# A third mixer whose up-projections from the latents go from float32 products to three products of rounded parts, and whose value products take two heads' columns

## The edit

- The weights of the up-projections come as three blocks (queries 256 x 768, keys 256 x 512, values 256 x 512) instead of two, and are split into upper (ScalarE, `round_up`) and lower part (VectorE, `up_rest`). Both scaled latents are split as well (`round_latent`, `latent_rest`).
- TensorE takes each of the three projections as three products of those parts.
- ScalarE rounds the second half of the output projection's weights a quarter at a time between the copies of the queries, and loads the table for the exponential after the copies of the values.
- A value product takes the 128 value columns of a pair of heads instead of the 64 of its own; the head's own 64 rows are read from the PSUM bank.

```diff
-                                "values": [(V4[:, n, h * HD:(h + 1) * HD], n * P, (n + 1) * P, qt * P, n == 0, n == 3)
+                                "values": [(V4[:, n, h // 2 * P:h // 2 * P + P], n * P, (n + 1) * P, qt * P, n == 0, n == 3)
...
+        UP_AT, UP_WIDTH = (0, 1536, 2560, 3584), (768, 512, 512)
+        up_upper = (Vr[:, 0:1536], OTlr[:, 1024:2048], Hlr[:, 0:1024])
+        latent_upper = (workr[:, 1024:1536], workr[:, 0:1024])
+        latent_full = (slice(0, 512), slice(512, 1536))
...
+            def split_parts(i, n):
+                pe.wait_ge(part_lower_made, 29 + i + 1)
+                pe.wait_ge(lo_tile, HI_TILES["latents"] + n + 1)
+                (wu, wl), (xu, xl) = up_parts(i), latent_parts(n)
+                return (xu, wu), (xu, wl), (xl, wu)
...
-                        for k in range(2):
-                            last = mm(PS[ml_q[j].b][0:96, m * T:(m + 1) * T], qu[:, k, h * 96:(h + 1) * 96],
-                                      QL[:, k, :], k == 0, k == 1)
+                        for n, (x, w) in enumerate(split_parts(0, 0)):
+                            for k in range(2):
+                                last = mm(PS[ml_q[j].b][0:96, m * T:(m + 1) * T], w[:, k, h * 96:(h + 1) * 96],
+                                          x[:, k, :], n == 0 and k == 0, n == 2 and k == 1)
...
-                for k in range(2):
-                    last = mm(PS[ml_k[j].b][:, :], ku[:, k, j * P:(j + 1) * P], KV[:, k, :], k == 0, k == 1)
+                for n, (x, w) in enumerate(split_parts(1, 1)):
+                    for k in range(2):
+                        last = mm(PS[ml_k[j].b][:, :], w[:, k, j * P:(j + 1) * P], x[:, k, :], n == 0 and k == 0, n == 2 and k == 1)
...
+            for j in range(4):
+                ml_v[j].open(pe)
+                for n, (x, w) in enumerate(split_parts(2, 1)):
+                    for k in range(2):
+                        last = mm(PS[ml_v[j].b][:, :], x[:, k, j * P:(j + 1) * P], w[:, k, :], n == 0 and k == 0, n == 2 and k == 1)
...
             latent_roots(0, 2)
+            ml_w[3].loaded(act)
+            round_up(0)
+            round_up(1)
             ml_kr.filled(act)
             copy(scr[0:96, 1536:2048], PS[ml_kr.b][0:96, :]).then_inc(ml_kr.bank.free, 1)
             latent_roots(1, 4)
+            round_up(2)
+            round_latent(0)
...
-            round_out(1)
-            act.activation(warm[:], C("ones")[:, 0:1], ACT.Exp)
+            round_latent(1)
             for j in range(4):
                 ml_q[j].filled(act)
                 copy(Fl[0:96, j * 512:(j + 1) * 512], PS[ml_q[j].b][0:96, :]).then_inc(ml_q[j].bank.free, 1)
+                round_out(1, (j,))
...
                 copy(V[:, n * 512:(n + 1) * 512], PS[ml_v[n].b][:, :]).then_inc(ml_v[n].bank.free, 1)
+            act.activation(warm[:], C("ones")[:, 0:1], ACT.Exp)
...
+            def up_rest(i):
+                ve.wait_ge(part_upper_made, 29 + i + 1)
+                tt(up_weights(i), up_weights(i, False), up_upper[i].bitcast(F32), ALU.subtract).then_inc(part_lower_made, 1)
+            def latent_rest(n):
+                ve.wait_ge(hi_tile, HI_TILES["latents"] + n + 1)
+                tt(scrr[:, latent_full[n]], scr[:, latent_full[n]], latent_upper[n].bitcast(F32), ALU.subtract).then_inc(lo_tile, 1)
...
             ve.tensor_copy(Fl[64:96, 2048:6144].rearrange("p (h t) -> p h t", h=8),
                            scr[64:96, 1536:2048].unsqueeze(1).to_broadcast([32, 8, 512])).then_inc(rope_done, 1)
             turned[0] += 1
+            latent_rest(1)
+            up_rest(2)
             for j in range(4):
                 turn(F[0:96, 2 * j:2 * j + 2, :], ml_qr[j], mc[0:96, 2144:2400], mc[0:96, 2400:2656], 2, 96)
```

More of the change, by code:

```diff
@@ L546, in build @@
         ml_ctx.freed_by = (h_tile, 2 * KT, 0)
-        ml_w = [Chunk(ring) for _ in range(3)] + [Chunk(ring, dmas=2)]
+        ml_w = [Chunk(ring) for _ in range(3)] + [Chunk(ring, dmas=3)]
         ml_pool = [J(0), J(1)]
@@ L724, in build @@
         FFN_NORM = (1, 3, 4)
-        HI_TILES = {0: 0, 1: KT, 2: 2 * KT, 3: 3 * KT, "mix": 4 * KT, 4: 6 * KT, 5: 7 * KT}
+        HI_TILES = {0: 0, 1: KT, 2: 2 * KT, 3: 3 * KT, "mix": 4 * KT, "latents": 6 * KT, 4: 6 * KT + 2, 5: 7 * KT + 2}
         CAUSAL_TURN = [(256, 0), (0, 128), (128, 256)]
@@ L781, in mla_specs @@
                                 "turn": [(n * P, n * P) for n in range(4)],
-                                "values": [(V4[:, n, h * HD:(h + 1) * HD], n * P, (n + 1) * P, qt * P, n == 0, n == 3)
+                                "values": [(V4[:, n, h // 2 * P:h // 2 * P + P], n * P, (n + 1) * P, qt * P, n == 0, n == 3)
                                            for n in range(4)],
                                 "rows": [(0, 512, 0)], "width": 512, "out": h, "first": qt == 0, "last": qt == 1,
-                                "factor": None, "scale": MLA_SCALE, "mask": None})
+                                "factor": None, "lands": (h % 2) * HD, "scale": MLA_SCALE, "mask": None})
             return out
@@ L879, in build, with up_weights, up_parts, latent_parts @@
         MIX_HALVES = (24, 26, 28)
+        UP_AT, UP_WIDTH = (0, 1536, 2560, 3584), (768, 512, 512)
+        up_upper = (Vr[:, 0:1536], OTlr[:, 1024:2048], Hlr[:, 0:1024])
+        latent_upper = (workr[:, 1024:1536], workr[:, 0:1024])
+        latent_full = (slice(0, 512), slice(512, 1536))
+        def up_weights(i, rounded=True):
+            return (wringr if rounded else wring)[:, ml_w[3].slot, UP_AT[i]:UP_AT[i + 1]]
+        def up_parts(i):
+            return tuple(w.rearrange("p (k n) -> p k n", k=2) for w in (up_upper[i], up_weights(i)))
+        def latent_parts(n):
+            return tuple(x.rearrange("p (k t) -> p k t", k=2) for x in (latent_upper[n], scrr[:, latent_full[n]]))
         def quarter_weights(c, q, rounded=True):
@@ L1040, in _ @@
             load(ml_w[3], a["q_up_2"][0])
-            src = a["kv_up_2"][0].rearrange("(k p) n -> p k n", p=P)
-            sp.dma_start(wring[:, ml_w[3].slot, 1536:3584].rearrange("p (k n) -> p k n", k=2),
-                         src).then_inc(ml_w[3].sem, 16)
+            for o, name in ((1536, "k_up"), (2560, "v_up")):
+                sp.dma_start(wring[:, ml_w[3].slot, o:o + 1024].rearrange("p (k n) -> p k n", k=2),
+                             a[name].rearrange("(k p) n -> p k n", p=P)).then_inc(ml_w[3].sem, 16)
             for c, h in zip(ml_out, range(2)):
@@ L1705, in _ @@
                                           Fl[0:96, (j - 1) * 512:j * 512]))
-            pe.wait_ge(lat_ready, 2)
             for j in range(4):
                 ml_k[j].open(pe)
-                for k in range(2):
-                    last = mm(PS[ml_k[j].b][:, :], ku[:, k, j * P:(j + 1) * P], KV[:, k, :], k == 0, k == 1)
+                for n, (x, w) in enumerate(split_parts(1, 1)):
+                    for k in range(2):
+                        last = mm(PS[ml_k[j].b][:, :], w[:, k, j * P:(j + 1) * P], x[:, k, :], n == 0 and k == 0, n == 2 and k == 1)
                 fill(ml_k[j], last)
[L1712 to L1716, removed]
+            for j in range(4):
[3 more added lines that the diff above has]
+                        last = mm(PS[ml_v[j].b][:, :], x[:, k, j * P:(j + 1) * P], w[:, k, :], n == 0 and k == 0, n == 2 and k == 1)
+                fill(ml_v[j], last)
             pe.wait_ge(rope_done, 6)
@@ L2247, in units @@
                             act.activation(H[:, h, :], PS[o[h].b][:, 0:T], ACT.Square).then_inc(sq_ready, 1)
-                        copy(dst, PS[o[h].b][0:dst.shape[0], 0:T]).then_inc(head_upper if part else o[h].bank.free, 1)
+                        lands = specs[i - 3].get("lands", 0)
+                        copy(dst, PS[o[h].b][lands:lands + dst.shape[0], 0:T]).then_inc(
+                            head_upper if part else o[h].bank.free, 1)
             def condition(f):
@@ L2426, in round_mix, with round_out, round_up, round_latent @@
                     copy(upper, w).then_inc(part_upper_made, 1)
[L2428 to L2432, removed]
-                    copy(ml_part(c, q), quarter_weights(ml_out[c], q, False)).then_inc(out_upper, 1)
+            def round_out(c, parts=range(4)):
+                if 0 in parts:
+                    ml_out[c].loaded(act)
+                    ml_hi[c].room(act)
+                for q in parts:
+                    copy(ml_part(c, q), quarter_weights(ml_out[c], q, False)).then_inc(out_upper, 1)
+            def round_up(i):
+                copy(up_upper[i], up_weights(i, False)).then_inc(part_upper_made, 1)
+            def round_latent(n):
+                act.wait_ge(lat_ready, n + 1)
+                copy(latent_upper[n], scr[:, latent_full[n]]).then_inc(hi_tile, 1)
             def latent(n):
@@ L3308, in out_rest, with latent_reciprocal, latent_scale @@
                        ALU.subtract).then_inc(out_lower, 1)
-            def latent_scale(n, groups, parts, gain, filled):
```

(16 more changed lines are left out.)

## The computation

```python
def mla_queries(q_lat, q_norm, q_up, ang):
    q = (rms_norm_2(q_lat, q_norm) @ q_up).reshape(b, n, MLA_HEADS, QK_NOPE + QK_ROPE)
    ...
def mla_keys_values(kv_in, kv_norm, kv_up, ang):
    kv_lat, k_rope = kv_in[..., :KV_LORA], kv_in[..., KV_LORA:]
    kv = (rms_norm_2(kv_lat, kv_norm) @ kv_up).reshape(b, n, MLA_HEADS, QK_NOPE + V_HEAD)
    k_nope, v = kv[..., :QK_NOPE], kv[..., QK_NOPE:]
    ...
def attend(q, k, v):
    s = jnp.einsum('bqhd,bkhd->bhqk', q, k).astype(jnp.float32)
    p = jax.nn.softmax(s, axis=-1).astype(v.dtype)
    return jnp.einsum('bhqk,bkhd->bqhd', p, v)
...
o_l = attend(q_l, concatenate([k_c, k_l]), concatenate([v_c, v_l]))
y_l = concatenate([multiscale_pool(...), o_l]) @ out_w
```

## Where the time went without the edit

| | before |
|---|---|
| median of 3 runs | 2307.47 us (2305.44 to 2316.72) |
| the profiled execution's own time | 2307.42 us |
| its span | 2305.6 us |
| TensorE (PE) busy | 2236.1 us, 97% |
| VectorE (DVE) busy | 1843.4 us, 80% |
| ScalarE (ACT) busy | 1324.6 us, 57% |
| granted TensorE clock, mean | 0.993 |
| chain that ended last, by engine | PE 83%, DVE 10%, DMA 3%, ACT 2% |

### Its profile

How to read it: one execution, slowest core, us unless ns; L and a number is a source line. 1 busy time by engine, 2 the same in 40 slices (tenths; PEclk the granted TensorE clock), 3 DMA queues, 4 the chain that set the end, 5 groups by cost and what they waited for, 6 DMA issues and landing times.

```text
span 2305.6 us, 31634 instructions
## 1 busy us (share of the span) xinstructions
PE 2236.1 (97%) x12971; PEld 1918.5 (83%) x12971; DVE 1843.4 (80%) x2332; ACT 1324.6 (57%) x1491; POOL 65.3 (3%) x96
## 2 busy tenths in 40 slices
PE   4999999999999999999999999999999999999997
PEld 3877999877999958999878788888888888888886
DVE  7956888854898656978855798989888888889897
ACT  3464443553533655534541687777777777777775
POOL 0000011000011000000000000000000000000000
PEclk9999999999999999999999999999999999999999
DMA  9745888633588613987444499999999999999991
GB/s 377 270 182 192 304 326 301 240 125 128 196 315 300 223 58 128 336 305 254 153 177 174 177 363 359 360 348 364 347 364 346 366 349 365 343 371 353 356 364 69
DMA packets 258766, 635.71 MB, mean 276 GB/s; under 512 B 9175, under 2 KB 21368, under 8 KB 257912
## 3 DMA queue, kind: packets, MB, share of 16 engines
q1 hardware_dynamic: 234104, 539.25, 64.2%
q0 software_dynamic: 24512, 94.38, 10.9%
HBM read 632.55 MB, written 1.05 MB: 275 GB/s over the span
## 4 chain that ended last, share of the span: by engine, by line
PE 83%; DVE 10%; DMA 3%; ACT 2%; issue 1%; SPq 0%; ACTq 0%; DVEq 0%
PE ps L1146 80%; DVE wring_rounded L2735 3%; DVE aring L2762 3%; DMA aring<-in_ada_rows 3%; PE ps L2067 1%; PE ps L1310 1%; DMA F<-in_ada_rows 1%; DVE work L2735 1%; DVE OT L2759 1%; DVE X L2742 1%; DVE rstd L2825 0%; PE ps L1285 0%; DVE work_rounded L2735 0%; DVE H L2735 0%; DVE X L2735 0%
## 5 line engine op out<-in xcount | busy, mean ns | idle before, releaser
L2735 DVE TENSOR_TENSOR wring_rounded<-wring,scr_rounded 128x2048 fp32r<-128x2048 f32 (+1 forms) x314 | 568.6, 1839 | 80.1 <-ACT scr_rounded L2125 79.8
L2125 ACT ACTIVATE scr_rounded<-wring 128x2048 fp32r<-128x2048 f32 (+1 forms) x314 | 480.2, 1553 | 195.1 <-PE ps L1146 130.4
L1146 PE MATMUL ps<-wring_rounded,OT_rounded 128*128 128x512 f32 (+1 forms) x1184 | 317.3, 393 | 5.1 <-ACT OT_rounded L2132 2.5
L1146 PEld LDWEIGHTS ps<-wring_rounded,OT_rounded 128*128 128x128 f32 x1184 | 221.7, 189 | 51.2 <-ACT wring_rounded L2125 5.4
L2762 DVE CUSTOM_DVE_ANT_0 aring<-aring,F,vec 128x1024 f32<-128x1024 f32 x152 | 187.8, 1280 | 35.9 <-DMA aring<-in_ada_rows 35.2
L2735 DVE TENSOR_TENSOR wring_rounded<-wring,H_rounded 128x2048 fp32r<-128x2048 f32 x84 | 192.1, 2287 | 26.6 <-ACT H_rounded L2125 26.5
L2735 DVE TENSOR_TENSOR wring_rounded<-wring,aring_rounded 128x2048 fp32r<-128x2048 f32 x84 | 192.3, 2290 | 16.3 <-ACT aring_rounded L2125 16.3
L2125 ACT ACTIVATE H_rounded<-wring 128x2048 fp32r<-128x2048 f32 x84 | 161.3, 1920 | 60.9 <-issue 39.6
L2125 ACT ACTIVATE aring_rounded<-wring 128x2048 fp32r<-128x2048 f32 x84 | 161.2, 1920 | 58.1 <-PE ps L1146 58.1
L1146 PE MATMUL ps<-work_rounded,F_rounded 128*128 128x256 f32 x1056 | 169.9, 283 | 0.0
L1146 PE MATMUL ps<-V_rounded,wring_rounded 128*128 128x256 f32 x1056 | 161.7, 285 | 4.6 <-DVE wring_rounded L2735 4.3
(11 more groups left out here) (334 smaller groups left out, 3745.4 us busy)
## 6 DMA issues: line engine op xcount, KB each, us to landing
wring<-in_moe_gate SPq DMA_DIRECT2D x56, 2048.0 KB, 8.1
wring<-in_moe_up SPq DMA_DIRECT2D x56, 2048.0 KB, 8.8
wring<-in_moe_down SPq DMA_DIRECT2D x56, 2048.0 KB, 8.1
aring<-in_ada_rows POOLq DMA_DIRECT2D x88, 1024.0 KB, 7.6
wring<-in_ffn_w_gate SPq DMA_DIRECT2D x10, 2048.0 KB, 9.2
wring<-in_ffn_w_up SPq DMA_DIRECT2D x10, 2048.0 KB, 13.3
wring<-in_ffn_w_down SPq DMA_DIRECT2D x10, 2048.0 KB, 9.5
wring<-in_diff_w_in SPq DMA_DIRECT2D x6, 2048.0 KB, 16.1
```

The lines of the kernel that those rows point to most:

```text
L1146: return pe.matmul(dst, lhsT, rhs, start=start, stop=stop, **kw)
L2125: return act.activation(dst, src, ACT.Copy, **kw)
L2735: return ve.tensor_tensor(dst, x, y, op)
```

## Measured

New time over old: 0.9951, so close to no change.

| | before | after |
|---|---|---|
| median | 2307.47 us (7 runs, 2303.59 to 2316.72) | 2294.97 us (7 runs, 2293.35 to 2303.96) |
| ratio, with 95% interval | | 0.9951 (0.9932 to 0.9970) |
| the profiled execution's span | 2305.6 us | 2291.6 us |
| from the first query product to the first score product | 28.82 us | 25.32 us |
| from there to the first product of the output projection | 44.40 us | 40.27 us |

The change takes 12.5 us off by the medians, 7 to 15.7 us by the interval.

The account below looks back on a forecast made before the run. The prediction took TensorE as the limit where the change acts, with VectorE taking over in the query stretch. Savings of 3 (keys and values), 2.9 (queries) and 1 us (value products) sum to 6.9, giving 2300.6 us, range 2296 to 2306.

Parts of the forecast that it names:

- the forecast 0.5%: Whole kernel: time stays within 0.5% of before, chance 0.92; faster by over 0.5% had 0.05, slower 0.03.
- 2.9 for the queries: Query stretch: ScalarE's hole goes, VectorE becomes the limit, keys start near 822.9 and not at 825.78, 2.9 us saved.
- 3 for keys and values: Key and value projections: 24 rounded records in 5.5 us each replace 16 float32 records in 7.03 us, saving 3 us.
- the term for the value products: Value products in the attention units: 128 columns take about 0.12 us each against 0.13 with 64, 1 us over 128 records.
- The forecast slower case: Query projection: roundings between ScalarE's copies make all four query groups wait, 13.4 us of holes, kernel at 2313.5 us.
- the forecast 6.9 us: Whole kernel: sum of savings on keys and values, queries and value products, 6.9 us or 0.3%.

## Review

### Why the forecast of little change was right, and its size too small

The main cause of the measured gain is a shorter stretch in the third mixer, from the first query product to the output projection: 73.2 us before, 65.6 after. It has two parts: the projections as products of rounded parts, with ScalarE's copies moved ahead, and the value products with 128 columns. That the gain stayed within the forecast 0.5% is partly luck: the ratio of 0.9951 is just inside, and its interval (0.9932 to 0.9970) reaches beyond.

The split projections were sized about right. With them alone, and the value products left at 64 columns, the stretch to the first score product fell by 5.15 us, where the forecast had 2.9 for the queries and 3 for keys and values. The queries gave 2.7, and by the path that was forecast: ScalarE's copies ahead of its roundings removed the hole of 3.34 us, and VectorE, delayed by two new subtractions of 1.2 us, became what the last turning products (those of the rotary step) wait for, in two holes of 0.94 and 1.01 us. The keys were forecast 11.15 us after the first query product and came after 11.31. Both halves of that were tried. With ScalarE's roundings and table load put back ahead of its copies the stretch to the first score product took 28.05 us against 25.32; with one subtraction moved behind the rotary steps the keys started 1.1 us earlier. The keys and values gave 2.4 instead of 3, counted by starts of records; counted from the end of the last turning product it is 2.8 for them and 2.3 for the queries. In the change itself TensorE's clock fell to 1.2 GHz from about 817 to 820 us, right behind the two holes, which took back 1.6 us (25.32 against 23.67 us) and was not forecast. The Trainium skill, in TensorE: Matmul & The Clock Gate, What's actually happening, gives the clock two states, half and full rate; the trace agrees, with 0.50 and 1.00 in whole microseconds of that stretch. Two other kernels kept the full clock in their traces, the one with the split projections alone behind two such holes, the one with the subtraction moved behind one.

The step that failed is the term for the value products, "about 0.13 against 0.12 us each ... that is 1 us". It measured 4.1 us: with the wide products alone, in the kernel before, the 16 attention units went from 44.40 to 40.27 us, 2.51 to 2.19 us a unit. (That is less than 16 x 0.32 us, as TensorE takes the first three score products before any value product and the last 16 value records in one row.) The forecast compared the mean length of one record, 1.09 us for 8 with 3.81 us for 32, taken from unlike neighbourhoods. Its rounding made it smaller still: 0.136 and 0.119 us differ by 0.017, which is 2.2 us for 128 records. A group of 64 columns also slows what stands next to it. Of 0.32 us a unit, 0.13 lie in the value products, 0.10 in the score product behind them and 0.09 in the transposes ahead of them. With other widths in one trace, 96 columns cost 2.17 us a unit, 128 cost 2.19 and 64 cost 2.51. So it is not narrowness as such, for 16 records in one row take 1.96 us with 64 columns and 2.01 us with 128. Nor is it the length of a load of weights, 136 ns with 64 columns and 192 ns with 128. It is the change between 64 columns and more: there the next load starts together with its product, 0.17 us after the load before it, where between 128 and 128 or 96 columns it starts 0.11 us ahead of its product. The Trainium skill, in TensorEngine Tiling (Array Packing), Key Properties, says that changing the tiling mode, not just the tile, drains the engine, and under Available Configurations it lists 128x64 as a mode of its own. The trace agrees with that as far as it goes: two changes a unit, about 0.1 us each at the neighbours, and none with 96 columns. That the mode is the mechanism is argued from it, not measured separately.

The forecast slower case, in which the interleaved roundings make every query group wait, did not come: ScalarE's roundings of 1.06 us fit between its copies.

The two parts make 5.15 + 4.1 - 1.6 = 7.65 us in a trace in which the clock falls in the stretch (73.2 - 65.6 = 7.6), and 9.3 without (73.22 - 23.67 - 40.27). That the stretch comes out near the forecast 6.9 us is luck: 3.1 us too little for the value products was offset by 0.75 us too much for the projections and by the 1.6 us of the fall. The kernel gained 12.5 and, measured again, 11.1 us. Nothing behind the stretch moved (1420.6 against 1420.3 us). What the profiled executions differ by ahead of it, 6.0 us where TensorE's work is unchanged, goes with falls of the clock between 420 and 560 us that one had and the other had not. The means over many runs hardly differ in clock: 0.9926 (7 runs) and 0.9924 (11) for the change, 0.9924 (18) and 0.9920 (22) for the kernel before. And at an equal mean clock of 0.993 the repeat of the change took 2293.99 to 2294.74 us where the kernel before took 2306.07 to 2308.60. So some 2 to 5 us of the gain are not placed. The times of the kernel do not add up by themselves either: the split projections alone took 5.2 us off (0.9 to 9.2 by the interval) and the wide value products alone at most 2.8, which reaches 11.1 only near the upper ends of both. The intervals of the whole change, 7 to 15.7 us and 7.4 to 15 us, hold both 7.65 and 9.3. Whether the rest is chance, or something that the two parts bring only together, stays open; in the stretch itself nothing of that kind shows.

### What to carry to other kernels

Price a small product by the distance from start to start of the whole group around it, not by its own mean length: what it does to its neighbours shows only there. Where 64 columns of weights stand among products of 128, try the full 128 and throw half the result away: here a unit took 2.19 us with 128 columns and 2.51 with 64, while 16 records in one row took the same within 0.05 us. When a wait is taken off one engine, look for the engine that ends the next one, and compare stretches inside a trace when the gain is smaller than what the clock does from run to run.

### What the runs showed of the hardware

- The step between 96 and 64 columns of float32 weights: 0.32 us for eight records and their neighbours, and no cost at all at 96. At a change to or from 64 columns the next load of weights starts together with its product instead of 0.11 us ahead of it. Sixteen records with 64 columns in one row take 1.96 us, with 128 columns 2.01.
- Half the clock, seen at 817 to 820 us behind two waits of 1 us, at 820.5 to 823.5 us behind one of 4.93 us, and at 815.5 to 818.5 us behind one of 3.34 us. Two traces with waits of 1 us did not have it, nor did the kernel before behind its 3.34 us.
- In an unchanged part of the program, 420 to 560 us, two traces differ by 5.2 us by such falls alone, and the time of a kernel goes with its mean granted clock: on one chip the kernel before took 2304.30 and 2305.24 us at 0.994, and 2319.54 us at 0.988.
